# A three-partition operand for the position-bias matmuls of three attention stages

### What does this kernel compute?

```python
s_w = jnp.einsum('bgrqd,bgkd->bgrqk', qc, kwc).astype(jnp.float32) - slopes * dist_w.astype(jnp.float32)
...
s_own = jnp.einsum('bgrqd,bgld->bgrql', qc, ko).astype(jnp.float32)
s_own = jnp.where(dist_o >= 0, s_own - slopes * dist_o.astype(jnp.float32), -jnp.inf)
...
s = s - slopes[:, None] * dist.astype(jnp.float32)[None, :]
```

### Which lines change?

KR shrinks from 128 partitions to 3. The transfer, the copy, and both operands of the bias matmuls now cover three partitions, so that the contraction runs over 3 rows and no longer over 128, of which 125 were zeros. The sums are the same.

```diff
--- before.py
+++ after.py
@@ -230,7 +230,7 @@
         IDR = sb("IDR", [P, P], F32R)
         ones = sb("ones", [P, P])
         MK = sb("MK", [P, P], F32R)
-        KR = sb("KR", [P, 288], F32R)
+        KR = sb("KR", [3, 288], F32R)
         S = sb("S", [P, 640])
         iota = sb("iota", [P, 8])
         C = sb("C", [P, NCOL])
@@ -321,7 +321,7 @@
 
         def slope(stage, h):
             c = 256 + h if stage != "mixer" else 272 + h
-            return KR[:, c:c + 1].broadcast_to([P, P])
+            return KR[0:3, c:c + 1].broadcast_to([3, P])
 
 
         nsa_pairs = [[(h, KV[:, :, 768 + 512 * i + 64 * (h // 4):832 + 512 * i + 64 * (h // 4)]) for i in range(2)] for h in range(16)]
@@ -509,10 +509,10 @@
                         else:
                             e.matmul(o[:, :, n - 128:n], IDR[:, :], MK[:, :].unsqueeze(1).broadcast_to([P, 2, P]), start=False, stop=False)
                         if h == h2:
-                            ins = e.matmul(o, slope(name, h), KR[:, 0:n].unsqueeze(1).broadcast_to([P, 2, n]), start=False, stop=True)
+                            ins = e.matmul(o, slope(name, h), KR[0:3, 0:n].unsqueeze(1).broadcast_to([3, 2, n]), start=False, stop=True)
                         else:
                             for u in range(2):
-                                ins = e.matmul(o[:, u, :], slope(name, h + u), KR[:, 0:n], start=False, stop=u == 1)
+                                ins = e.matmul(o[:, u, :], slope(name, h + u), KR[0:3, 0:n], start=False, stop=u == 1)
                         ins.then_inc(up("full", ("s", name, i, t)))
 
                 def turn(m):
@@ -2033,7 +2033,7 @@
             e.wait_ge(*at("tri"))
             e.tensor_copy(MK[:, :], AR[:, 0:128])
             e.wait_ge(*at("kr"))
-            e.tensor_copy(KR[:, 0:280], AR[:, 128:408]).then_inc(up("dve", ("fixed",)))
+            e.tensor_copy(KR[:, 0:280], AR[0:3, 128:408]).then_inc(up("dve", ("fixed",)))
             e.wait_ge(*at("cols"))
             e.wait_ge(*at("iota"))
             nsa()
@@ -2095,7 +2095,7 @@
             e.wait_ge(*at("zeros2"))
             e.affine_select(out=AR[:, 0:128], in_=AR[:, 0:128], compare_op=ALU.is_ge, fill=FAR, base=0, pattern=[[-1, P]],
                             channel_multiplier=1).then_inc(up("pool", ("tri",)))
-            e.dma_start(AR[:, 128:408], d["kr"]).then_inc(up("kr", ("kr",), by=16), 16)
+            e.dma_start(AR[0:3, 128:408], d["kr"]).then_inc(up("kr", ("kr",), by=16), 16)
             e.wait_ge(*at("land", 3))
             e.wait_ge(*at("bl", 1))
             e.dma_start(XNF[:, 0:480], d["ct"]).then_inc(up("ct", ("ct",), by=16), 16)
@@ -2185,8 +2185,8 @@
     ct = np.where(dc[:, :, None, :] >= 0, -slopes.astype(np.float32)[None, None, :, None] * dc[:, :, None, :].astype(np.float32), -BIG)
     mult = (dist >= 0) * ((dist <= 128) * 1.0 + (dist % 4 == 0) + (dist % 16 == 0))
     lm = np.where(mult > 0, np.log(np.maximum(mult, 1)), FAR).astype(np.float32)[:, 128:384]
-    kr = np.zeros((P, 280), np.float32)
-    kr[0:3, 0:256] = np.arange(256) - 192
+    kr = np.zeros((3, 280), np.float32)
+    kr[:, 0:256] = np.arange(256) - 192
     left = np.concatenate([slopes, 2.0 ** -np.arange(1.0, 9)]).astype(np.float32)
     for i in range(3):
         kr[i, 256:280] = (left.view(np.uint32) & np.uint32(0xFFFF0000)).view(np.float32)
```

### What did one profiled run look like?

The page is one execution under the profiler, slowest core; times in us unless marked ns, Lnnn a source line. Parts: engine busy times, 40 slices in busy tenths (PEclk is TensorE's granted clock), DMA queues, the critical chain, the costliest instruction groups (busy, mean ns, idle before and its releaser), DMA issues.

```text
span 1384.7 us, 15618 instructions
## 1 busy us (share of the span) xinstructions
PE 1256.9 (91%) x5907; PEld 1029.0 (74%) x5907; DVE 975.9 (70%) x1307; ACT 742.7 (54%) x1057; POOL 15.9 (1%) x35
## 2 busy tenths in 40 slices
PE   7987999899998977989999979998987788999996
PEld 5875777788877766778787768877766676888885
DVE  4568957698987768569989765676766395446564
ACT  6364636577776655447777564342334364434342
POOL 0000000000000000000000000000001001000000
PEclk9998999999999998999999999999998999999998
DMA  9440043699995313329999653577765443256530
GB/s 352 149 166 31 36 152 131 243 368 348 357 366 199 131 69 139 145 107 355 362 353 370 261 194 116 217 289 294 279 240 204 175 182 132 97 182 240 215 153 31
DMA packets 41178, 291.84 MB, mean 211 GB/s; under 512 B 4704, under 2 KB 5088, under 8 KB 6288
## 3 DMA queue, kind: packets, MB, share of 16 engines
q1 hardware_dynamic: 40176, 287.82, 54.8%
q0 software_dynamic: 784, 2.63, 0.6%
q10 hardware_dynamic: 144, 0.39, 0.1%
HBM read 289.78 MB, written 1.05 MB: 210 GB/s over the span
## 4 chain that ended last, share of the span: by engine, by line
PE 76%; DVE 15%; ACT 6%; issue 2%; DMA 1%; DVEq 0%; POOL 0%; ACTq 0%; POOLq 0%
PE ps L416 22%; PE ps L418 21%; PE ps L417 21%; DVE wl L1408 4%; PE ps L434 2%; ACT wh L1035 2%; DVE AR L1582 1%; DVE S L1512 1%; ACT XN L1047 1%; PE ps L858 1%; PE ps L534 1%; ACT AR L1100 1%; DVE AR L1605 1%; PE ps L683 1%; PE ps L684 1%
## 5 line engine op out<-in xcount | busy, mean ns | idle before, releaser
L1408 DVE TENSOR_TENSOR wl<-ring,wh 128x2048 fp32r<-128x2048 f32 x232 | 529.1, 2290 | 167.8 <-ACT wh L1035 164.2
L1035 ACT ACTIVATE wh<-ring 128x2048 fp32r<-128x2048 f32 x232 | 441.1, 1913 | 106.4 <-PE ps L418 106.2
L416 PE MATMUL ps<-wh,XH 128*128 128x512 f32 x1040 | 416.1, 400 | 20.2 <-DVE wl L1408 13.2
L418 PE MATMUL ps<-wh,XL 128*128 128x512 f32 x1040 | 408.4, 393 | 0.0
L417 PE MATMUL ps<-wl,XH 128*128 128x512 f32 x1040 | 407.5, 392 | 0.0
L416 PEld LDWEIGHTS ps<-wh,XH 128*128 128x128 f32 x1040 | 196.9, 189 | 66.6 <-issue 15.8
L418 PEld LDWEIGHTS ps<-wh,XL 128*128 128x128 f32 x1040 | 196.6, 189 | 43.0
L417 PEld LDWEIGHTS ps<-wl,XH 128*128 128x128 f32 x1040 | 196.9, 189 | 37.8
L416 PE MATMUL ps<-wh,HT 128*128 128x512 f32 x360 | 146.6, 407 | 22.4 <-DVE wl L1408 8.6
L417 PE MATMUL ps<-wl,HT 128*128 128x512 f32 x360 | 143.6, 399 | 0.0
L418 PE MATMUL ps<-wh,HT 128*128 128x512 f32 x360 | 143.3, 398 | 0.0
(11 more groups left out here) (292 smaller groups left out, 1302.8 us busy)
## 6 DMA issues: line engine op xcount, KB each, us to landing
ring<-stream_dram SPq DMA_DIRECT2D x272, 1024.0 KB, 5.5
H<-x_dram SPq DMA_DIRECT2D x2, 512.0 KB, 5.1
out_dram<-XN SPq DMA_DIRECT2D x2, 512.0 KB, 2.7
XN<-ag_dram POOLq DMA_DIRECT2D x1, 768.0 KB, 4.4
AR<-pT_dram POOLq DMA_DIRECT2D x2, 256.0 KB, 2.9
AR<-g_final_dram POOLq DMA_DIRECT2D x1, 512.0 KB, 4.0
C<-cols_dram ACTq DMA_DIRECT2D x1, 385.0 KB, 4.8
ring<-stream_dram SPq DMA_DIRECT2D x2, 144.0 KB, 2.7
```

Source lines behind the costliest of these rows:

```text
L416: e.matmul(o, ah, bh, start=start, stop=False)
L418: return e.matmul(o, al, bh, start=False, stop=stop)
L1035: e.activation(wh[:, k % WBUF, :], ring[:, n % RING, :], ACT.Copy, scale=1.0).then_inc(up("whi", ("whi", k)))
L1408: e.tensor_tensor(wl[:, k % WBUF, :], ring[:, n % RING, :], h.bitcast(F32), ALU.subtract).then_inc(up("wlo", ("wlo", k)))
```

### How long did it take before?

| what | us |
|---|---|
| time, median of 3 runs | 1387.83 (1386.74 to 1389.64) |
| profiled execution, its own time | 1386.74 |
| its span | 1384.7 |
| TensorE matmul busy | 1256.9 (91%) |
| VectorE busy | 975.9 (70%) |
| ScalarE busy | 742.7 (54%) |
| chain that ended last | PE 76%, DVE 15%, ACT 6% |

### What was expected?

In the attentions TensorE and VectorE take turns, with VectorE closer to full. Of 17 us of stalls added to TensorE, 4 to 5 us were to reach the end, with little gained at the start: 1392 us, range 1386 to 1399.

### Faster or slower?

Slower: a run takes 0.88% more time than it did.

| | before | after |
|---|---|---|
| time, median of 4 runs, us | 1387.98 (1386.74 to 1389.64) | 1401.37 (1399.28 to 1403.47) |
| span of the profiled execution, us | 1384.7 | 1397.9 |
| TensorE matmul busy, us | 1256.9 | 1283.3 |
| VectorE busy, us | 975.9 | 977.8 |

The kernel became slower: the ratio to before is 1.0088, with a 95% interval of 1.0062 to 1.0112. The busy time of TensorE's matmuls rose by 26.4 us, VectorE's and ScalarE's by less than 2; instructions and columns are the same.

The account below looks back on a forecast made before the run.

Parts of the forecast that it names:

- No gain from fewer rows: Attention stages: the 80 bias matmuls stream the same columns, weight loads keep 128 columns, so three partitions save no time.
- No gain at the start: Copy into KR: the shorter transfer gives little; VectorE could start some 0.35 us earlier at most, limited by ScalarE's first output.
- A stall at each change of rows, as at the change of columns: Bias matmuls: 128 rows to few and back stalls like the loader's 0.17 us idle at each 64-column change, paid twice.
- The size on TensorE: 32 bias matmuls of the first attention and 24 pairs elsewhere: about 0.3 us each, 17 us more on TensorE.
- The share that reaches the end: Of TensorE's added time (some 10 us first attention, 7 us others), a quarter to a third, 4 to 5 us, arrives.

### Why was the prediction too low?

**Main cause.** 1392 us were forecast, with 1386 to 1399 as the range, and 1401.4 measured. At each bias matmul of three rows TensorE goes from 128 rows to three and back, and its weight loads, which otherwise run ahead, pause for 0.25 us at both changes (full granted clock). That costs TensorE 0.72 us per head of the first attention, which has two such matmuls: heads that were by turns 3.58 and 4.02 us apart became 4.30 and 4.74 us apart. That the change of rows is the cause is shown by four runs. With 120 rows in place of 128 there was no pause and the time was 1387.6 us, like before; with 64 rows it was 1400.0 us, like the 1401.4 us of 3 rows; with 3 rows, but two bias matmuls side by side and so half the changes, it was 1391.6 us; and that order with 128 rows took 1388.2 us. Whether the array itself runs empty at a change, or only the loads are held back, these runs do not separate.

**No gain from fewer rows: right.** The matmul streams the same columns with 3 rows as with 128, and its weight load took 0.18 us where it took 0.19. Leaving out 125 rows of zeros made nothing on TensorE shorter.

**No gain at the start: right.** VectorE's copy of the operand began 0.91 us earlier, but VectorE then waited 1.00 us for ScalarE's outputs, and the first projection began at 17.96 us instead of 17.79.

**A stall at each change of rows, as at the change of columns: right.** The forecast took it from the 0.17 us that the loader waits where the kernel goes to 64 output columns and back. The Trainium skill ("TensorEngine Tiling (Array Packing)", section "Key Properties") says that changing the tiling mode drains the engine; the traces agree, with 0.25 us of pause on each side for 3 and for 64 rows and none for 120.

**The size on TensorE: too small.** 0.3 us per excursion to three rows was forecast; 0.36 was measured per bias matmul in the first attention and 0.38 to 0.39 per pair of them in the others, at full clock: 32 x 0.36 + 24 x 0.39 = 20.9 us against the 17 us forecast. TensorE's busy time grew by 26.4 us. The other 5.5 us lie in the first two attentions, which ran longer at half granted clock. There a change costs more (from the first to the second bias matmul of the first head it took 1.66 us instead of 1.07, where the granted clock was 0.50 in both traces; at full clock 0.97 instead of 0.58), but so does every other matmul: in the run with 120 rows, which has no pauses, a longer stretch at half clock raised TensorE's busy time in the first attention from 62.99 to 66.72 us. The two were not separated. With the share that the forecast let through, a quarter to a third, 26.4 us would have come to 6.6 to 8.8 us at the end, so the size is the smaller part of the miss.

**The share that reaches the end: the step that failed.** The forecast let a quarter to a third of TensorE's added time through, 4 to 5 us, because TensorE was idle for 11 of the 74 us of the first attention and VectorE was the fuller engine. It was 13.4 us of 26.4, half. The 11 us were a mean over unlike stretches. In the three windows from 142 to 154 us of the kernel before, TensorE was busy for 4.00 of 4 us, and VectorE for 3.24, 3.93 and 3.93, so TensorE had no room there, although the chain of waits named VectorE alone; after the change it named TensorE alone. Of the eight distances between heads from 142 us on, six grew by 0.71 to 0.74 us, the whole price, and only the two that held a longer wait before (4.95 and 5.31 us) took it in: the eight together grew by 3.6 us (32.64 us became 36.19). In the other two attentions, where the forecast had TensorE waiting mostly for VectorE, less came through: the way from the first bias matmul to the last grew by 3.0 us in the second, of some 6 us added there at full clock, and by 1.1 us in the third, of some 3. So the forecast's share was about right for the third and failed mainly in the first, where that way grew by 9.2 us, of some 11.5 added at full clock.

**The clock: a part that is not fully separated.** Of these 9.2 us the other 5.6 lie before 142 us, where the granted clock differs between the two traces: it averaged 0.94 over the stage before and 0.85 after (its half level, 1.2 GHz, shows as 0.50). The run with 120 rows, which has no stalls and no loss in its median, had 0.50 from 114 to 126 us as well, and the bias matmul of its sixth head came at 134.96 us instead of 132.08. So up to 2.9 us of the 5.6 can be a half clock that a kernel without stalls meets in some executions too, and some 2.7 us are left for the stalls. The whole executions show that the clock has a part, too. At the same mean granted clock of 0.957 the kernel before took 1389.6 and 1390.1 us in two executions, and with 64 rows it took 1397.5 us in one: 7.5 to 7.9 us of loss are left at equal clock, of the 12 us between the medians. The rest can be a lower clock that comes with the few rows: it was 0.957 to 0.965 in 30 executions of the kernel before, and 0.946 to 0.954 in 23 of the kernel after. How the rows would bring it down was not followed up. The half clock of the first attention is not the main cause: with the bias matmuls side by side the clock was at 0.50 from 114 to 126 us too, and the time was 1391.6 us.

### What carries over to other kernels?

Leaving zero rows out of a contraction saved no TensorE time here, and where it took a matmul among full ones to 64 or to 3 rows, it cost about 0.36 us (at full granted clock) each time it went there and back; keep such a matmul at full height, or put several side by side. Before taking a share of added engine time as hidden, read the windows of a few microseconds where the stage repeats steadily, not the stage's mean: TensorE, at 85% over the stage, was at 100% where it counted. Where two engines are about level, the chain can name one of them alone: here it named VectorE, and the time added to TensorE arrived in full in six of eight distances between heads.

### What was not expected of the hardware?

3 rows and 64 rows cost the same to 1.4 us in 1400, and 120 rows cost nothing; between 64 and 120 nothing was tried. The pause is longer for a change of rows (0.25 us) than for the change from 128 to 64 columns in the same stretch (0.17 us).
